# The order of weight and constant loads, and the place of one rounding, in a hybrid attention layer

## What was changed

Three things move. The loads of the first three w_g chunks are issued ahead of the load of w_iq. The seven constants, which were loaded together after the last w_g chunk, are loaded in a new order, one or two behind each of the last five w_g chunks. And ScalarE rounds own chunk 0 after it has kept the eight a_tok tiles and before it copies iq_tok; before, it did so after the first of the indexer's relus. Own chunks 1 and 2 are rounded one relu earlier than before. The rounding of the first three own chunks now waits for the split of w_iq instead of for the w_iq products.

```diff
--- before.py
+++ after.py
@@ -321,6 +321,8 @@
                 t, half = STATE_TILES[i % (T - 1)], i // (T - 1)
                 sp.dma_start(xu_raw[:, i % XRAW, :], d["x"][tiles(t), XW * half:XW * (half + 1)]).then_inc(xu_in[i % XRAW], 16)
 
+            beside = ([("const", const[:, :])], [("w_gate", wg[GP:GP + RANK, :]), ("b_gate", wg[GP + RANK:GP + RANK + 1, :])],
+                      [("valid", valid[:, :])], [("qgain", qgain[:, :]), ("kgain", kgain[:, :])], [("gain_o", gain_o[:, :])])
             sp.dma_start(norm_g[:, :], d["norm_g"]).then_inc(first_in, 16)
             for k in range(K):
                 load_w(k)
@@ -330,13 +332,13 @@
                         sp.wait_ge(hT_ready, i - 7)
                         sp.wait_ge(x_squared, i - 7)
                     sp.dma_start(x_raw[:, i % 8, :], d["xT"][k * P:(k + 1) * P, 512 * half:512 * half + 512]).then_inc(xT_in[i % 8], 16)
+            for i in range(K, K + RAW):
+                load_w(i)
             sp.dma_start(w_iq[:, :, :], d["w_iq"]).then_inc(iq_in, 16)
-            for i in range(K, 2 * K):
+            for i in range(K + RAW, 2 * K):
                 load_w(i)
-            for name, dst in (("const", const[:, :]), ("qgain", qgain[:, :]), ("kgain", kgain[:, :]), ("gain_o", gain_o[:, :]),
-                              ("w_gate", wg[GP:GP + RANK, :]), ("b_gate", wg[GP + RANK:GP + RANK + 1, :]),
-                              ("valid", valid[:, :])):
-                sp.dma_start(dst, d[name]).then_inc(const_in, 16)
+                for name, dst in beside[i - K - RAW]:
+                    sp.dma_start(dst, d[name]).then_inc(const_in, 16)
             for i in range(2 * K, 3 * K):
                 load_w(i)
             load_own(0, 3)
@@ -770,10 +772,21 @@
             act.wait_ge(hT_ready, 2 * K)
             act.wait_ge(sq_added, 2 * K)
             run(flat(wiq_hi[:, :, :]), flat(w_iq[:, :, :]), ACT.Copy).then_inc(wiq_rounded, 1)
+            def round_own(m):
+
+                if m >= RING:
+                    act.wait_ge(own_used, m - RING + 1)
+                else:
+                    act.wait_ge(wiq_split, 1)
+                i = NSHARED + m
+                act.wait_ge(w_in[i % RAW], 16 * (i // RAW + 1))
+                run(own_hi[m % RING][:, 0:own_width(m)], raw[:, i % RAW, 0:own_width(m)], ACT.Copy).then_inc(own_rounded, 1)
+
             act.wait_ge(rstd_ready, 1)
             for t in range(T):
                 act.wait_ge(a_made, t + 1)
                 run(a_tok[:, t, :], bank[t][:, 0:WA], ACT.Copy, scale=rstd[:, t:t + 1]).then_inc(a_kept, 1)
+            round_own(0)
 
             r_own = rstd[:, OWN:OWN + 1]
             act.wait_ge(iq_made, 1)
@@ -784,16 +797,6 @@
             act.wait_ge(iqT_made, 1)
             run(flat(iq_hi[0:IDIM, :, :]), bank[4][0:IDIM, :], ACT.Copy).then_inc(iq_rounded, 1)
 
-            def round_own(m):
-
-                if m >= RING:
-                    act.wait_ge(own_used, m - RING + 1)
-                else:
-                    act.wait_ge(iq_made, 1)
-                i = NSHARED + m
-                act.wait_ge(w_in[i % RAW], 16 * (i // RAW + 1))
-                run(own_hi[m % RING][:, 0:own_width(m)], raw[:, i % RAW, 0:own_width(m)], ACT.Copy).then_inc(own_rounded, 1)
-
             act.wait_ge(a_kept, T)
             for h in range(IH):
                 act.wait_ge(dots_made, h + 1)
@@ -801,8 +804,8 @@
                     act.wait_ge(dots_added, h - 1)
                 a = (6, 4)[h % 2]
                 run(relus[:, h % 2, :], flat(ps[:, a:a + 2, :]), ACT.Relu).then_inc(dots_relu, 1)
-                if h < RING:
-                    round_own(h)
+                if h < RING - 1:
+                    round_own(h + 1)
 
             def keep_logits(r):
```

## The computation

```python
def hybrid_layer(x, norm_g, w_in, att_q_gain, att_k_gain, pool_w, pool_scale,
                 gla_w_gate, gla_b_gate, gla_out_gain, w_out):
    h = rms_norm(x, norm_g)
    proj = h @ w_in                      # (S, 1024) @ (1024, sum of IN_SPLITS)
    (aq, ak, av, az, iq, ik, iw, pu, pz, gq, gk, gv, gg, gz) = split_columns(proj)
    q = rms_norm(aq.reshape(B, S, ATT_HEADS, ATT_HEAD_DIM), att_q_gain) * (ATT_HEAD_DIM ** -0.5)
    k = rms_norm(ak.reshape(B, S, ATT_HEADS, ATT_HEAD_DIM), att_k_gain)
    v = av.reshape(B, S, ATT_HEADS, ATT_HEAD_DIM)
    iq = iq.reshape(B, S, IDX_HEADS, IDX_DIM)
    iw = iw * (IDX_HEADS ** -0.5)
    # score = sum over 4 indexer heads of relu(iq . ik) * iw; the best 256 keys of
    # each query are attended to
    ya = sparse_attention(q, k, v, iq, ik, iw).reshape(B, S, ATT_WIDTH) * jax.nn.silu(az)
    yb = pool_mixer(pu, pool_w, pool_scale) * jax.nn.silu(pz)
    glog = jax.nn.log_sigmoid((gg @ gla_w_gate + gla_b_gate).astype(jnp.float32)) / GLA_TAU
    yc = gla_chunked(gq, gk, gv, glog)   # gated linear attention, 4 heads
    yc = rms_norm(yc, gla_out_gain).reshape(B, S, GLA_VAL_WIDTH) * jax.nn.silu(gz)
    y = jnp.concatenate([ya, yb, yc], axis=-1) @ w_out
    return x + y
```

## The kernel as it stood

| what | value |
|---|---|
| time, median of 3 runs | 243.18 us (242.93 to 243.34) |
| spans of the cores in the profiled execution | 232.9 to 241.1 us |
| longest span, core 5, mean granted TensorE clock | 241.1 us, 0.950 |
| shortest span, core 6, mean granted TensorE clock | 232.9 us, 0.983 |
| span of the core shown on the profile page | 240.4 us |
| TensorE busy, on that page | 226.8 us (94%) |
| GpSimd busy, on that page | 173.9 us (72%) |
| ScalarE busy, on that page | 123.0 us (51%) |
| median from issue to landing, own chunk of 192 KB | 2.4 us |

### One profiled run, no edit

One profiled execution on the slowest core, in us unless ns is written; L12 is line 12 of the kernel. 1 busy time (PEld: TensorE's weight loads), 2 busy tenths in 40 slices (PEclk: granted clock), 3 DMA queues, 4 the chain that ended last, 5 costly groups with the idle time before them and its releaser, 6 DMA issues.

```text
span 240.4 us, 3768 instructions; the slowest of 8 cores (232.9 to 241.1 us)
## 1 busy us (share of the span) xinstructions
PE 226.8 (94%) x1325; PEld 200.6 (83%) x1325; DVE 183.1 (76%) x331; ACT 123.0 (51%) x233; POOL 173.9 (72%) x161
## 2 busy tenths in 40 slices
PE   7599999999999999999989999999769999999994
PEld 5488888998667989999978898998468888999773
DVE  0499996259988999999999999974996698951122
ACT  2665573064425567753639275788625464622210
POOL 1589569889746389599999889874999999940020
PEclk9799999999756999999999999999968999999999
DMA  5999733733422323414133543363958994010002
GB/s 112 266 313 277 233 92 69 197 101 98 121 65 67 82 87 143 117 47 128 48 104 114 146 142 90 106 154 106 328 149 264 246 232 168 0 56 34 0 0 87
DMA packets 16899, 31.18 MB, mean 130 GB/s; under 512 B 2401, under 2 KB 9074, under 8 KB 16626
## 3 DMA queue, kind: packets, MB, share of 16 engines
q1 hardware_dynamic: 16882, 30.96, 44.6%
HBM read 30.43 MB, written 0.52 MB: 129 GB/s over the span
## 4 chain that ended last, share of the span: by engine, by line
PE 61%; POOL 19%; DVE 8%; DMA 4%; issue 4%; ACT 2%; SPq 0%; DVEq 0%; ACTq 0%; POOLq 0%
PE ps L382 16%; PE ps L383 14%; PE ps L384 14%; POOL own_lo L1253 11%; PE ps L675 4%; PE ps L654 4%; PE ps L718 2%; DMA x_raw<-in_xT 2%; POOL rk L1275 2%; DMA raw<-in_w_own 2%; PE ps L644 2%; PE ps L677 2%; DVE ksq L1029 2%; POOL nl L1280 2%; PE ps L475 1%
## 5 line engine op out<-in xcount | busy, mean ns | idle before, releaser
L1253 POOL TENSOR_TENSOR own_lo<-raw,own_hi 128x384 fp32r<-128x384 f32 (+2 forms) x40 | 55.1, 1392 | 18.7 <-ACT own_hi L795 18.2
L1068 DVE TENSOR_SCALAR_CACHE_REDUCE relus<-scores,cand 128x1024 uint8<-128x1024 f32 x32 | 40.6, 1270 | 0.0
L795 ACT ACTIVATE own_hi<-raw 128x384 fp32r<-128x384 f32 (+2 forms) x40 | 23.0, 579 | 18.3 <-DMA raw<-in_w_own 9.6
L382 PE MATMUL ps<-wa_hi,hT_hi 128*128 128x468 f32 x64 | 24.7, 386 | 2.8 <-DVE hT_lo L1012 2.8
L383 PE MATMUL ps<-wa_lo,hT_hi 128*128 128x468 f32 x64 | 24.6, 385 | 0.0
L384 PE MATMUL ps<-wa_hi,hT_lo 128*128 128x468 f32 x64 | 24.3, 380 | 0.0
L1141 DVE SCALAR_TENSOR_TENSOR xu_lo<-xu_raw,rstd,xu_hi 128x512 fp32r<-128x512 f32 x14 | 18.8, 1344 | 6.9 <-ACT xu_hi L846 6.9
L675 PE MATMUL ps<-kd,xu_hi 128*128 128x384 f32 x56 | 20.0, 409 | 3.6 <-DVE kd L1128 2.4
L1012 DVE SCALAR_TENSOR_TENSOR hT_lo<-x_raw,norm_g,hT_hi 128x512 fp32r<-128x512 f32 x16 | 15.3, 954 | 7.9 <-ACT hT_hi L764 7.9
L1362 POOL TENSOR_TENSOR wo_lo<-wo_raw,wo_hi 128x1024 fp32r<-128x1024 f32 x8 | 20.6, 2574 | 0.7
L382 PE MATMUL ps<-wg_hi,hT_hi 128*128 128x288 f32 x64 | 19.9, 311 | 0.3 <-PE ps L384 0.2
(11 more groups left out here) (240 smaller groups left out, 655.7 us busy)
## 6 DMA issues: line engine op xcount, KB each, us to landing
x_raw<-in_xT SPq DMA_DIRECT2D x16, 256.0 KB, 5.7
raw<-in_w_own SPq DMA_DIRECT2D x16, 256.0 KB, 2.9
wo_raw<-in_w_out SPq DMA_DIRECT2D x8, 512.0 KB, 5.0
xu_raw<-in_x SPq DMA_DIRECT2D x14, 256.0 KB, 4.6
raw<-in_w_a SPq DMA_DIRECT2D x8, 234.0 KB, 5.5
raw<-in_w_own SPq DMA_DIRECT2D x8, 224.0 KB, 2.6
raw<-in_w_own SPq DMA_DIRECT2D x8, 192.0 KB, 2.4
raw<-in_w_gv SPq DMA_DIRECT2D x8, 192.0 KB, 2.5
```

What stands on the lines that cost most here:

```text
L382: mm(out, a_hi, b_hi, start=start, stop=False, **more)
L795: run(own_hi[m % RING][:, 0:own_width(m)], raw[:, i % RAW, 0:own_width(m)], ACT.Copy).then_inc(own_rounded, 1)
L1068: link(vec.tensor_scalar(out=seen[:, 0:S], in0=scores[:, :], scalar1=threshold, scalar2=None, op0=op, op1=ALU.add, accum_out=cnt[:, :]))
L1253: gp.tensor_tensor(own_lo[m % RING][:, 0:width], raw[:, (NSHARED + m) % RAW, 0:width], own_hi[m % RING][:, 0:width].bitcast(F32), ALU.subt ...
```

## Expected

TensorE was taken to bound the kernel: core 6's 232.9 us with dots 5.2 us later gives 238.1, plus 5 for the clock 243.1, plus 2.1 over the longest span 245.2. Predicted 245.0 us, range 240.5 to 248.0.

## On the chip

Change in run time: +0.62%.

The kernel after takes 245.32 us (median of 11 executions, 244.09 to 246.03), against 243.34 us before (median of 11). The ratios and their intervals leave out executions in which one half of the chip was disturbed, and they are not the quotients of the medians. The ratio is 1.0062, with a 95% interval of 1.0033 to 1.0091: the kernel is 0.6% slower.

What follows compares the result with a forecast made beforehand.

Steps and rivals of the forecast that it cites:

- The hole in TensorE: TensorE, waiting for the copy of iq_tok ahead of the w_g products, idles from about 56.3 to 62.8 us.
- a term for the clock: After the hole the granted clock drops on every core; some falls into the hole, so 5 us is charged.
- the new load order: The reordered loads remove GpSimd's waits, so every core splits w_v as core 6 does, sixth chunk done at 59.4.
- the landing of own chunk 0: In the sixth w_v chunk's buffer: requested at 59.4, landed 2.4 us later at 61.8, rounded by 62.3.
- the first dots: The dots begin 3.6 us after the copy of iq_tok began, at 65.9, 5.2 us behind core 6's 60.70.
- small holes around 60 to 70 us: TensorE is busy from 12 us on except for these.
- core 6 as the base: Core 6 before, with neither GpSimd's wait nor the clock drop, spans 232.9 us; the losses are added to it.
- the way to the other side: The clock holds or drops mostly within the hole; every core becomes core 6 plus the hole, 240.2 us; no separate chance given.

## Looking back

### Why the prediction was right, and where its terms were off

The kernel became 0.6% slower, 245.3 us after 243.3, and 245.0 was predicted. The hole in TensorE was foreseen with its place and its size; that the sum came within 0.3 us is partly luck, since a term for the clock that was 3 us too large stood in for losses that the prediction did not look at.

The main cause is one wait at the head of ScalarE's queue. The change rounds own chunk 0 ahead of the copy of iq_tok, the indexer's queries, which TensorE transposes next. The chunk takes the buffer of the sixth w_v chunk, which GpSimd has split at 59.1 us; it lands at 61.9, and ScalarE, whose copy of iq_tok could have run at about 55.6, stands idle for 7.3 us before it. TensorE waits 6.4 us on core 7 and 6.3 to 6.8 on the other cores. With that one call moved behind the copies of the indexer's tiles and everything else left as it is, the kernel took 242.4 us beside 245.5 us for the kernel after on the same chip, TensorE no longer waited for iq_tok, and its longest wait there, for another tile, was 1.1 us on every core. The Trainium skill says the same of the queue in "PSUM — Partial Sum Buffer", section "Engine vs sequencer instructions": ScalarE's, VectorE's and GpSimd's queues are strict FIFO. The trace agrees: in those 7.3 us ScalarE ran nothing that stood behind.

The prediction step by step:

- It said that the new load order takes GpSimd's wait for w_v away and that w_v can't be split sooner than rstd is made. Right: on core 7 the first w_v chunk is split at 50.19 us, directly behind rstd, and on no core is more than 0.3 us of the wait left.
- It put the landing of own chunk 0 at 61.8 us and the hole of TensorE at 56.3 to 62.8. Measured on core 7: 61.9, and a wait of 6.4 us up to 62.9. Right; the chunk was requested 0.2 us sooner than predicted, at 59.2, and took 2.8 us to land instead of 2.4.
- It put the first dots at 65.9 us. They began at 67.9. It had left the clock out of this step: transposes and w_g products ran at half clock from 62.9 to 67.4, which cost about 2.2 us. With the hole filled by matmuls that nobody reads, the clock stayed at 1.00 and the dots began at 65.95.
- It took 5 us for the clock, by two stretches of core 5 before that averaged 0.60 and 0.50. This term was mis-sized in its place: it measured 2.0 us. The clock was at half for 6.8 us instead of almost 14, and 2.3 of them fell into the hole, where they cost nothing. Against core 6 of the kernel before, core 7 lost 2.0 us there beyond the hole (7.2 us later at the dots, less the 5.2 of the hole). Another 1.7 us were lost around 175 us, where the kernel has a second low stretch. The prediction put nothing there; it called TensorE busy but for small holes around 60 to 70 us, though the page before has TensorE at 7 and 6 tenths from 168 to 180 us. Core 6 before, whose span is 232.9 us (time, TensorE busy, granted clock, DMA share, GB/s), against 1.00, 0.89 and 0.54 on core 7 after:

```profile
166.00:172.00 6.00, 3.62 (x15) 0.87 0.79 245
172.00:178.00 6.00, 6.00 (x33) 0.84 0.49 175
178.00:184.00 6.00, 6.00 (x43) 1.00 0.91 279
```

  Losses here are 0.78 and 0.96 us (6 us times 0.13 and 0.16), against 0.66 and 2.76 after: 1.7 us more. All the other cores before but core 2 had the longer stretch there too, so this is the choice of core 6 as the base and not shown to come from the change. The sum 232.9 + 5.2 + 2.0 + 1.7 is 241.8, and core 7 spans 242.1. The prediction had 243.1. The execution profiled was the shortest of the 11, so that its span is also about 1 us below the usual. The term that was too large covered both.
- It gave the clock holding, or falling mostly into the hole, as the way to the other side, with 240.2 us. About a third of the low stretch fell into the hole, and no core kept the clock: it averaged 0.50 to 0.60 from 60 to 66 us on all eight.
- It took core 6 before as what every core would be without the hole, and so implied that the low clock of the others came from GpSimd's waits. This did not hold, and the kernel before already showed it. On its core 0, the one of the page, GpSimd does not wait for w_v, and TensorE's longest wait from 52 to 72 us is the 1.1 us of core 6. Yet its clock is down for 13.7 us from about 63 us on, and it spans 240.4 us:

```profile
PE ps L382 <- DVE iq_lo L1046: 1.1, 1, 1.1
```

```profile
PE   7599999999999999999989999999769999999994
...
PEclk9799999999756999999999999999968999999999
```

  With only the loads reordered TensorE's longest wait in the stretch was 1.1 us, and still the clock fell to half for some 13.7 us on three of eight cores; with the call moved behind iq_tok it fell on five of eight. Those kernels took 242.4 us and not 235. The prediction's number rested on it less, as it charged a drop to every core anyway.

Why a 6.4 us hole moves the time by only 2 us: the time is that of the slowest core. Before, the cores fall into two groups. In the executions beside which the moved call was measured, 36 of 80 core spans lay below 237 us, on average at 233.9, and 44 above, on average at 239.8; each of these ten executions has cores of the second group, and they set the time. After, all 64 spans lie above 237 us, on average at 240.5. By these averages the hole costs the cores that kept the clock over 6 us. Those that did not keep it lose under 1 us on average: they have the hole now, but 6.8 us at half clock in place of up to 13.7, and part of that while TensorE is idle. The mean of the cores rose from 237.2 to 240.5 us, and the median of the slowest core from 241.4 to 243.6. Why the slowest of them rose by 2.2 us and not by less than 1 is not settled; in the profiled execution of the kernel after, the second low stretch around 175 us lasts 10.2 us on four cores, and in that of the kernel before nowhere more than 6.8.

Where the gain of the loads went: the waits that they remove were real (2.4 to 3.4 us of GpSimd for w_v on five cores, up to 4.9 us of TensorE for own chunks), but they were worth little where the clock fell all the same. Core 5 before, with a wait of 3.6 us, spans 241.1 us, and core 0, with 1.1, spans 240.4, both with 13.7 us at half clock. With the call moved behind iq_tok the mean of the cores is 237.6 us, against 237.2 before, and the ratio to the kernel before is 1.0007 (0.9955 to 1.0059): no gain that these runs can measure.

### What to carry to other kernels

An operation that waits for a transfer blocks all that stands behind it on its engine: before it is moved forward, work out when its input lands, here from the buffer that it reuses, and put it behind everything that is ready sooner. Of a kernel whose time is the slowest core's, read all cores: here a change that cost the cores 3.3 us on average showed as 2.2. A low clock beside a wait is not yet caused by it: look for a core that has the low clock without the wait, as core 0 before did here, or take the wait away and look again.

### What the runs showed of the hardware

- The clock fell from 2.4 to 1.2 GHz on some cores and not on others, with one program, one execution and equal waits. With own chunk 0 rounded behind iq_tok, TensorE waited 1.1 us on every core between 12 and 90 us; five cores then ran about 13.7 us at half clock and spanned 237.8 to 239.8 us, three kept it and spanned 232.6 to 234.8. The Trainium skill, "TensorE: Matmul & The Clock Gate", section "What's actually happening", says that the rate has two states, 1.2 and 2.4 GHz, and calls it run-variable how many matmuls of one kernel run at the lower one. The trace agrees: many whole stretches average 0.50 or 1.00, and here even the cores of one execution differ. What decides it on a core is not settled here.
- The low stretch had several lengths. Behind the hole of 6.3 to 6.8 us it was 6.8 us on all eight cores. With only the rounding moved, and a hole of 6.1 to 9.6 us, it was 6.8 us on six cores, and 10.2 on the two whose holes were longest (8.3 and 9.6 us). In the kernel before it was 13.7 us on four cores, 10.2 on one, 6.8 on one and absent on two; with only the loads reordered it was 13.6 to 13.7 us on three cores. The wait ahead of it does not decide it alone: cores 5 and 7 before waited 3.6 and 3.2 us, went on with the same products, and had 13.7 and 6.8 us. What does was not tried.
- 28 matmuls of 128x468 put into the hole held the clock: 1.00 from 54 to 90 us on all eight cores, where without them it was 0.50 to 0.60 from 60 to 66 us.
